# Recurrent layer: seven products per pair for heads 1 to 15, with weight sums made by DMA

**Profiler page.** The page is one execution under the profiler, slowest core; times in us unless marked ns, Lnnn a source line. Parts: engine busy times, 40 slices in busy tenths (PEclk is TensorE's granted clock), DMA queues, the critical chain, the costliest instruction groups (busy, mean ns, idle before and its releaser), DMA issues.

```text
span 2215.2 us, 41355 instructions
## 1 busy us (share of the span) xinstructions
PE 2186.1 (99%) x17137; PEld 2164.5 (98%) x17137; DVE 1678.4 (76%) x2790; ACT 1176.8 (53%) x1617; POOL 27.6 (1%) x46
## 2 busy tenths in 40 slices
PE   8999999999999999999999999999999999999999
PEld 7899999999999999999999999999999999999899
DVE  6888888888888888522467777777777777777776
ACT  6766666666666666422445445454444455445443
POOL 0000000000000000100000000000000000000000
PEclk9999999999999999999999999999999999999999
DMA  8433333333333336454422222222222222223453
GB/s 269 136 97 97 98 107 105 111 106 97 99 102 98 108 106 189 112 144 118 136 85 77 85 78 84 82 80 78 76 83 81 85 76 84 86 67 123 117 170 94
DMA packets 398481, 234.08 MB, mean 106 GB/s; under 512 B 9860, under 2 KB 379063, under 8 KB 398263
## 3 DMA queue, kind: packets, MB, share of 16 engines
q1 hardware_dynamic: 346230, 193.73, 30.4%
q10 hardware_dynamic: 52064, 37.71, 5.2%
HBM read 198.94 MB, written 32.46 MB: 104 GB/s over the span
## 4 chain that ended last, share of the span: by engine, by line
PE 90%; DVE 4%; ACT 3%; issue 1%; DMA 1%; ACTq 0%; SPq 0%; DVEq 0%
PE psum L753 44%; PE psum L961 27%; PE psum L1160 5%; PE psum L877 3%; PE psum L737 2%; ACT work L1204 1%; PE psum L852 1%; PE psum L800 1%; PE psum L826 1%; PE psum L836 1%; ACT act_hi L1204 1%; PE psum L923 1%; PE psum L902 1%; DVE w_lo L1754 1%; ACT w_hi L1204 1%
## 5 line engine op out<-in xcount | busy, mean ns | idle before, releaser
L753 PE MATMUL psum<-act_hi,w_hi 128*128 128x272 f32 x2876 | 609.4, 293 | 1.1 <-DVE act_lo L1846 0.8
L753 PE MATMUL psum<-act_lo,w_hi 128*128 128x272 f32 x2876 | 595.0, 288 | 0.0
L753 PE MATMUL psum<-act_hi,w_lo 128*128 128x272 f32 x2860 | 593.1, 289 | 0.0
L1204 ACT ACTIVATE w_hi<-w_raw 128x1024 fp32r<-128x1024 f32 (+1 forms) x358 | 372.9, 1051 | 399.0 <-PE psum L753 161.5
L753 PEld LDWEIGHTS psum<-act_hi,w_hi 128*128 128x128 f32 x2876 | 452.7, 189 | 2.4 <-DVE act_lo L1846 1.0
L753 PEld LDWEIGHTS psum<-act_lo,w_hi 128*128 128x128 f32 x2876 | 453.3, 189 | 0.0
L753 PEld LDWEIGHTS psum<-act_hi,w_lo 128*128 128x128 f32 x2860 | 448.7, 189 | 0.0
L1754 DVE TENSOR_TENSOR w_lo<-w_raw,w_hi 128x1024 fp32r<-128x1024 f32 x177 | 221.0, 1249 | 233.2 <-ACT w_hi L1204 232.8
L1204 ACT ACTIVATE work<-work 128x544 f32<-128x544 f32 (+6 forms) x336 | 235.0, 732 | 267.5 <-DVE work L2007 177.9
L961 PE MATMUL psum<-act_hi,w_hi 128*128 128x272 f32 x960 | 278.7, 290 | 1.8 <-DVE w_lo L1760 1.0
L961 PE MATMUL psum<-act_hi,w_lo 128*128 128x272 f32 x960 | 276.9, 288 | 0.0
(11 more groups left out here) (340 smaller groups left out, 3593.3 us busy)
## 6 DMA issues: line engine op xcount, KB each, us to landing
w_raw<-in_w_in SPq DMA_DIRECT2D x239, 512.0 KB, 4.1
w_raw<-in_w_out SPq DMA_DIRECT2D x62, 512.0 KB, 6.3
out<-work ACTq DMA_DIRECT2D x47, 256.0 KB, 4.5
x_residual<-work ACTq DMA_DIRECT2D x32, 272.0 KB, 4.0
work<-x_residual SPq DMA_DIRECT2D x32, 272.0 KB, 3.8
w_chain<-in_w_in SPq DMA_DIRECT2D x15, 512.0 KB, 4.5
full<-x_residual SPq DMA_DIRECT2D x8, 544.0 KB, 7.6
o_spill<-work ACTq DMA_DIRECT2D x15, 272.0 KB, 2.1
```

The source lines that it names most:

```text
L753: mm = pe.matmul(acc[par][:, j, :], at, a[:, k, j * HT:(j + 1) * HT], start=(k == 0 and n == 0), stop=(k == last and n == 2))
L1204: return nc.scalar.activation(out, in_, f, **kw)
```

**Old kernel.**

| | before |
|---|---|
| time, median of 3 runs | 2215.59 us |
| profiled execution, span | 2215.2 us |
| PE busy | 2186.1 us (99%) |
| DVE busy | 1678.4 us (76%) |
| ACT busy | 1176.8 us (53%) |
| POOL busy | 27.6 us (1%) |
| DMA moved | 234.08 MB, mean 106 GB/s |

**Computes.**

```python
for layer in range(2):
    h = rms_norm(x, norm_w[layer])
    a, b, c, g = split(h @ w_in[layer], 4)      # (T, 2048) @ (2048, 8192)
    if layer == 0:                              # stick-breaking attention
        o = stick_breaking(rms_norm(a, q_w), rms_norm(b, k_w), c)
    else:                                       # HGRN2, chunkwise
        logf = minimum(logaddexp(log(lb), log1p(-lb) + log_sigmoid(b)), 0)
        kk = (1 - lb) * sigmoid(-b)
        o = rms_norm(hgrn2(silu(a), kk, c, logf, S0), out_w)
    x = x + (o * silu(g)) @ w_out[layer]
```

**Patch.** Heads 1 to 15 of layer 1 get the seven products per pair as well: 14 pieces of 24 matmuls a head in place of 8 halves of 48. The four weight sums of each pair are not made by VectorE: GpSimd issues 128 DRAM-to-DRAM transfers of 960 KB (16 row chunks, 8 steps each, 64 of them with an accumulating add), paced over layer 0 by the count of finished pieces; layer 1 loads the finished sums as it does plain weights. The ring of these heads has three slots in place of four. VectorE combines the products from PSUM, and forms sums and differences of the activations once, during head 0. The mixer of a head is spread over 14 steps. ScalarE takes over the level-0 scores, the decays' differences and part of the gate arithmetic; finished heads are kept in DRAM and read back for the output projection. Where `rec_act` and `rec_dve` only have their stages moved they are not shown.

```diff
-OUT_BASE.append(LAYER_BASE[1] + IN_HALVES)
+OUT_BASE.append(LAYER_BASE[1] + HEAD_HALVES + ALL_PIECES)
+REC_PAIRS = 2 * (H - 1)
+SUM_CHUNKS = 2 * KH
+SUM_COLS = (H - 1) * P
+SUM_START = 4
 PLAIN = 3
...
+    sums_d = [[nc.dram_tensor(f"weight_sum_{t}_{i}", (KH * P, SUM_COLS), F32, kind="Internal").ap()
+               for i in range(4)] for t in range(2)]
     with ExitStack() as ctx:
         def sb(name, shape, dt=F32):
...
+        REC_B = [B11, T3, T2, None, B21, T4, B22]
+        def rec_slot(n):
+            return n % 3 if n < HEAD_HALVES else (n + 1) % 3
+        def rec_before(n):
+            if n < 3:
+                return LAYER_BASE[1] + n - 4
+            return LAYER_BASE[1] + {HEAD_HALVES: 6, HEAD_HALVES + 1: 7, HEAD_HALVES + 2: 5}.get(n, n - 3)
+        def rec_piece(h, s):
+            return HEAD_HALVES + (h - 1) * HEAD_PIECES + s
         def out_tiles(q):
             return 2 * (PLAIN + q)
...
+            def rec_load(n, src):
+                sp_eng.wait_ge(lo_ready, rec_before(n) + 1)
+                sp_eng.dma_start(w_raw[:, rec_slot(n)], src).then_inc(raw_loaded[rec_slot(n)], 16)
+            def rec_half(u):
+                rec_load(u, w_in_v[1][u % 2][:, :, (u // 2) * D:(u // 2) * D + P])
+            def rec_fast(h, s):
+                t, idx = s // PRODUCTS, s % PRODUCTS
+                if idx in (0, 4, 5):
+                    tile = FAST_TILES[t][(0, 0, 1)[(0, 4, 5).index(idx)]]
+                    src = w_in_v[1][0 if idx == 0 else 1][:, :, tile * D + h * P:tile * D + h * P + P]
+                else:
+                    src = sums_v[t][{1: 0, 2: 2, 3: 1, 6: 3}[idx]][:, :, (h - 1) * P:h * P]
+                rec_load(rec_piece(h, s), src)
...
+                    for u in range(HEAD_HALVES):
+                        rec_half(u)
+                    for i in range(3):
+                        sp_eng.wait_ge(sum_added[i], 16 * len(range(i, 8 * SUM_CHUNKS, 3)))
                     for h in range(1, H):
-                        for u in range(HEAD_HALVES):
-                            in_half(l, h, u)
+                        for s in range(HEAD_PIECES):
+                            rec_fast(h, s)
...
+            def weight_part(t, row, kh, rows):
+                at = FAST_TILES[t][row] * D + P
+                return w_in[1, kh * KH * P + rows.start:kh * KH * P + rows.stop, at:at + SUM_COLS]
+            def sum_step(step, c):
+                t, rows = c // KH, slice(c % KH * P, c % KH * P + P)
+                out = sums_d[t][(0, 1, 0, 1, 2, 2, 3, 3)[step]][rows, :]
+                src = (weight_part(t, 0, 0, rows), weight_part(t, 1, 0, rows), weight_part(t, 1, 0, rows),
+                       weight_part(t, 1, 1, rows), sums_d[t][1][rows, :], weight_part(t, 0, 0, rows),
+                       sums_d[t][2][rows, :], weight_part(t, 0, 1, rows))[step]
+                n = len(sum_number)
+                sum_number[step, c] = n
+                if n >= 3:
+                    pool.wait_ge(sum_added[n % 3], 16 * (n // 3))
+                if step >= 2:
+                    before = sum_number[(0, 0, 0, 1, 3, 4, 5, 6)[step], c]
+                    pool.wait_ge(sum_added[before % 3], 16 * (before // 3) + 16)
+                if step in (2, 3, 5, 7):
+                    ins = pool.dma_start(out, src, accum_op=ALU.add)
+                else:
+                    ins = pool.dma_start(out, src)
+                ins.then_inc(sum_added[n % 3], 16)
+            sum_number = {}
+            for slot in range(SUM_CHUNKS + 5):
+                for step, lag in enumerate((0, 0, 1, 1, 2, 3, 4, 5)):
+                    if 0 <= slot - lag < SUM_CHUNKS:
+                        pool.wait_ge(half_done, SUM_START + len(sum_number) * 3 // 2)
+                        sum_step(step, slot - lag)
...
+            def rec_product(h, s):
+                t, idx, n = s // PRODUCTS, s % PRODUCTS, rec_piece(h, s)
+                q = PAIRS_IN + 2 * (h - 1) + t
+                x, w_, y, z = fast_banks(t)
+                bank, fresh, r = (x, w_, y, z, x, w_, z)[idx], idx < 4, rec_slot(n)
+                if h == 1 and t == 0 and idx < 4:
+                    pe.wait_ge(evacuated, LAYER_TILES + 3 + idx // 2)
+                elif idx < 4:
+                    pe.wait_ge(fast_added, q * EVACS + (1, 5, 4, 6)[idx])
+                elif idx == 4:
+                    pe.wait_ge(prod_1_copied, q + 1)
+                else:
+                    pe.wait_ge(fast_added, q * EVACS + (EVACS + idx - 3))
+                if h == 1 and t == 0:
+                    if idx in (1, 2):
+                        pe.wait_ge(diff_lo_ready, REC_HI + 6 + idx)
+                    elif idx == 3:
+                        pe.wait_ge(rec_t1_lo, KH)
+                    elif idx == 5:
+                        pe.wait_ge(diff_lo_ready, REC_HI + 8 + 2)
+                pe.wait_ge(lo_ready, LAYER_BASE[1] + n + 1)
+                for k in range(KH):
+                    if idx == 3:
+                        b_hi, b_lo = rec_t1[0][k], rec_t1[1][k]
+                    else:
+                        b_hi, b_lo = [b[:, k, :] for b in REC_B[idx]]
+                    for m, (w, a) in enumerate(((w_hi, b_hi), (w_hi, b_lo), (w_lo, b_hi))):
+                        mm = pe.matmul(bank, w[:, r, k, :], a, start=fresh and k == 0 and m == 0,
+                                       stop=k == KH - 1 and m == 2, skip_group_check=True)
+                mm.then_inc(half_done, 1)
...
-                    first_stage(l, 0)
                     for h in range(0, H - 1):
-                        for u in range(HEAD_HALVES):
-                            in_half(l, h + 1, u)
-                            mixer_stage(l, h, u)
-                        first_stage(l, h + 1)
+                        for s in range(HEAD_PIECES):
+                            rec_product(h + 1, s)
+                            if s == 0:
+                                rec_turn_v(h)
+                            elif s % 2:
+                                rec_stage(h, s // 2)
+                    rec_turn_v(H - 1)
...
+            def rec_hi(n):
+                if n >= HEAD_HALVES + ALL_PIECES:
+                    hi(LAYER_BASE[1] + n, n - HEAD_HALVES - ALL_PIECES)
+                    return
+                slot = rec_slot(n)
+                act.wait_ge(half_done, rec_before(n) + 1)
+                act.wait_ge(raw_loaded[slot], 4 * (HEAD_HALVES + OUT_HALVES) + 16 * sum(rec_slot(i) == slot for i in range(n + 1)))
+                func(w_hi[:, slot], w_raw[:, slot], ACT.Copy).then_inc(hi_ready, 1)
+            def rec_prod_1(h, t):
+                q = PAIRS_IN + 2 * (h - 1) + t
+                act.wait_ge(half_done, LAYER_BASE[1] + rec_piece(h, PRODUCTS * t) + 1)
+                act.wait_ge((r_cum, gate_ready)[t], h + H * t)
+                func(Y[:, FAST_TILES[t][0], 0:HT], fast_banks(t)[0], ACT.Copy).then_inc(prod_1_copied, 1)
...
+            def put_0(h):
+                act.wait_ge(r_lev, h * NL + 1)
+                act.wait_ge(rec_rows_cleared, 1)
+                scores = M01.rearrange("p a (c x) -> p (a c) x", c=2)
+                dst = A[:, 0:SEQ].rearrange("p (n j) -> p n j", n=NB)
+                for b, (at, w) in enumerate(((0, 96), (96, 64), (160, 32))):
+                    rows = slice(32 * b, 32 * b + 32)
+                    ins = func(dst[rows, :, P - w:P], scores[rows, :, at:at + w], ACT.Copy)
+                    ins.then_inc(r_put_0, 1) if b == 2 else ch.done(ins)
...
+                    for b in range(5):
+                        n = P if b < NB else SAMPLE
+                        cols = slice(b * P, b * P + n)
+                        ins = func(kd[:, cols], cum[:, cols], ACT.Exp, scale=-1.0,
+                                   bias=cum[:, cols.stop - 1:cols.stop])
+                        ins.then_inc(r_kde, 1) if b == NB else ch.done(ins)
+                    if 0 < h <= O_KEPT:
+                        func(part_hi, gate_r, ACT.Copy).then_inc(rec_part_hi, 1)
...
+            def rec_lo(n):
+                if n >= HEAD_HALVES + ALL_PIECES:
+                    lo(LAYER_BASE[1] + n, n - HEAD_HALVES - ALL_PIECES)
+                    return
+                slot = rec_slot(n)
+                dve.wait_ge(hi_ready, LAYER_BASE[1] + n + 1)
+                dve.tensor_tensor(w_lo[:, slot], w_raw[:, slot], w_hi[:, slot].bitcast(F32), ALU.subtract
+                                  ).then_inc(lo_ready, 1)
+            def rec_fast_add(h, s):
+                t, idx = s // PRODUCTS, s % PRODUCTS
+                if idx < 2:
+                    return
+                q = PAIRS_IN + 2 * (h - 1) + t
+                r1, r2 = FAST_TILES[t]
+                x, w_, y, z = fast_banks(t)
+                c11, c12, c21, c22 = Y[:, r1, 0:HT], Y[:, r1, HT:T], Y[:, r2, 0:HT], Y[:, r2, HT:T]
+                def done(n):
+                    dve.wait_ge(fast_added, q * EVACS + (EVACS + n))
+                def put(out, a, b, op):
```

(111 more changed lines are left out.)

562 lines of the change are left out of this document (292 added, 270 removed).

**Forecast.** TensorE was taken to bound the recurrent layer before, VectorE (53.3 us a head against 52.3) after the change. 2215.6 - 51 us gained in fifteen heads + 10 us of charges = 2175 us, range 2140 to 2220.

**Outcome.** Run time went up by 8.4%.

| | before | after |
|---|---|---|
| time, median | 2215.59 us | 2401.48 us (5 runs, 2391.89 to 2413.65) |
| ratio | | 1.0839, 95% interval 1.0819 to 1.0858 |
| scan of head 0 starts | 1123.0 us | 1220.2 us |
| from there, per recurrent head | 58.4 us | 64.6 us |
| from the scan of head 15 to the end | 216.0 us | 222.7 us |

The kernel became 8.4% slower. The profiled execution is the slowest of the five. In the two profiled executions (2215.2 and 2411.9 us) the 196.7 us of difference split into 97.2 us before the first scan, 92.8 us in fifteen recurrent heads, and 6.7 us behind them. So the recurrent layer, which lost an eighth of its projection matmuls, did not merely gain less than hoped: it lost, and the attention layer, whose computation was not touched, lost about as much again.

What follows compares the result with a forecast made beforehand.

Steps and rivals of the forecast that it cites:

- a gain of 51 us in the recurrent layer: Recurrent layer: 3.4 us saved in each of 15 heads, 51 us gained in place of 91.
- some 10 us of losses: Charges against the gain: 8 us for stalls and 2 us for differences of activations made during head 0.
- TensorE's own work falls by 6.1 us a head to 52.3 us.: Recurrent heads: projection falls from 384 to 336 matmuls at 0.127 us; TensorE alone would gain the layer 91 us.
- VectorE needs 53.3 us a head.: Recurrent heads: 45.0 us plus 7.3 for low parts and 4.7 for combining, less 3.7 moved or merged away.
- I expect about 55 us a head: Recurrent heads: time per head, above VectorE's 53.3 us, with in-order work and waits on both other engines.
- Only three slots of look-ahead: Recurrent heads: look-ahead named among the reasons for about 55 us a head against VectorE's 53.3 us; no separate size.
- The transfers cost 8 us of stalls.: Attention layer: weight sums written beside it slow weight loads, but look-ahead hides most; 8 us charged.
- The price of the traffic: Attention layer: weight sums write 126 MB, wanting at least 440 us of all DMA engines, more where they accumulate.
- three slots at some 4 us a piece: Attention layer: this look-ahead hides most of the longer landing of weight loads that landed in 5.3 us.
- The strongest way to the other side: Attention layer: transfers delay weights of some 200 pieces about 0.5 us each, 100 us, about 2265 us; slower 0.12.
- 2 us for differences of activations made during head 0: Head 0: charge of 2 us for making the differences of activations there.

**Why the prediction was wrong.**

The forecast was 2175 us, a gain of 51 us in the recurrent layer less some 10 us of losses; measured were 2401 us. From the forecast to the profiled execution (2411.9 us) it is some 237 us: 144 in the fifteen heads (64.6 us each for 55), 87 ahead of the first scan (97.2 lost for 10) and 6.7 behind the heads. The main cause is twofold, and each half was reproduced by itself: an order of instructions that makes ScalarE and VectorE take turns in the recurrent layer (64.6 us a head in place of 58.4; moving only the low parts one step later brought it to 55.9), and contention of the weight-sum transfers with the weight loads of the attention layer (67.0 us when added alone to the kernel before, 93.2 us less when taken out of the kernel after).

- **TensorE's own work falls by 6.1 us a head to 52.3 us.** The removed matmuls are real (6176 recorded in fifteen heads where there were 6913). But this gain exists only while TensorE sets the pace, and it ceased to.

- **VectorE needs 53.3 us a head.** Right: 785.62 us in fifteen heads are 52.4 us. The low parts were priced at 1.221 us and measured 1.219, the combinations at 0.441 and 0.434.

- **"I expect about 55 us a head", 1.7 us above VectorE's work.** This is the first step that failed. It added up engine totals and put a small sum on the waits, without following the order of two queues through one step. ScalarE queues the high part of a piece behind exponentials that wait for VectorE; VectorE opens its next step with the low part of that piece. Each then idles while the other works: in a window of 600 us 87 us before VectorE's low parts, and 93 us before ScalarE's chief work for the mixer. VectorE had 12.2 us a head of idle time on top of 52.4 us of work, which makes the 64.6 us. The kernel before shows the same two waits in the same window, 87.0 us of VectorE and 120.2 us of ScalarE, but VectorE had 45.0 us of work in 58.4 us and TensorE never stood still: they cost nothing then. With 7.4 us a head more to do, they came on top.

- **"Only three slots of look-ahead" as the limit.** Refuted. A fourth slot with both parts made three pieces ahead left the head at 64.6 us; four slots with the low part made one step later took 56.6 us; three slots with that same order took 55.9 us. The ring's size is not what matters, the distance between the two queues is. With the order mended, the forecast of 55 us a head is nearly met, and 93% of VectorE's time is work.

- **The transfers cost 8 us of stalls.** This is the second step that failed, mis-sized by a factor of eight to twelve: 67.0 us alone on top of the kernel before, 93.2 us as the difference between the full change and the change without them. The price of the traffic was fair as a bandwidth (125.84 MB took 20.6% of 16 engines over 2411.9 us, 497 us). What failed was the overlap: that three slots at some 4 us a piece, 12 us at most, would hide most of the longer landing. The two kinds of traffic come in unequal packets: 125.84 MB in 14848 packets are 8.5 KB each, against 0.55 KB for the queue of the weight loads; by the queues' shares a packet of the sums holds an engine for 0.54 us and one of the weights for 0.03 us. The weight loads landed in 11.7 us in the median and 24.9 at worst, in place of 5.0 and 6.9, and a slot also has to wait for its high and low parts. The Trainium skill, "DMA: Bandwidth & Descriptors", section "Queues, rings and completion order", says that each engine takes turns between queues a whole packet at a time. The landing times agree with that, but no trace here shows the order inside an engine, nor that the page's packets are the ones counted here. The rival, that 0.92 to 0.95 of all engines' time is simply near full, was not separated from it: no run changed the size or the pace of the transfers. So the mechanism is argued; that the transfers cause the late loads is shown. One such late load holds the chain of waits of the full change for 19.68 us, and TensorE then stands for 8.55 us. First the chain, then TensorE's timeline:

```profile
535.62 19.68 DMA w_raw<-in_w_in
```

```profile
559.68 0.80 PE L896 MATMUL psum<-qk_hi,ones_r 128*128 128x512 f32 x1 [8.55 <-DVE qk_lo L2138]
```

- **"The strongest way to the other side": each of 200 pieces waits 0.5 us for its weights, 100 us in all, 2265 us.** Nearly the size of the attention layer's part (97.2 us), but a slower kernel was given a chance of 12%, and the recurrent half was on no list. With only the order mended, so with the contention left, the kernel took 2281.7 us, near that figure. Without transfers and with the order mended the kernel took 2195.83 us (four slots, one operand left out), so of the whole idea some 20 us are left as long as the sums cost nothing.

- **The granted clock.** It was not in the forecast. Over the recurrent heads its mean fell from 1.00 to 0.94, that is some 12% of the time at 1.2 GHz in place of 2.4. In one head (1503 to 1548 us) it was 0.50 soon after TensorE's waits of 2.48 and 3.4 us for the mixer (9 matmuls from 1516 to 1518 us at 0.50, 18 in the next 2 us at 1.00), and stayed at 1.00 after one of 1.79 us. It looks like an amplifier and was next to none in this layer: 28 extra matmuls ahead of one of these waits, without the transfers, lifted it from 0.94 to 0.97 and the head took 64.6 us in place of 64.9; mending the order brought it to 1.00 by itself. The Trainium skill, "TensorE: Matmul & The Clock Gate", section "HAM oscillation — how this bites in real kernels", tells of a kernel whose waits for data bring the clock down again and again, and charges it for that. The rows agree that the clock falls after waits, but here, where another engine sets the pace, what it cost was 0.3 us a head at most for the half that was tried. The attention layer differs, since TensorE set the pace there. From 210 to 810 us 599 matmuls fewer were done (4118 for 4717), which at 0.127 us is 76 us, but TensorE stood still for only 52 us. An estimate from these numbers is that most of the other 24 us, about a third of the loss in that stretch, is the lower clock (0.95); no run tried it.

What stays open: the 67.0 and 93.2 us for the same transfers differ, and runs of the full change scatter from 2391.89 to 2413.65 us, where the kernel before keeps within 2.4 us; how the late loads fall against the attention mixer was not followed. The profiled execution is the slowest of the five, and the time per head repeats, so the scatter probably lies in the attention layer. If all of it does, the fastest lost 97.2 - 21.8 = 75.4 us there, an estimate that brings the two sizes closer. The forecast charged 2 us for differences of activations made during head 0; with the transfers left out the first scan starts 4.0 us later than before, and what share of that is the differences is open. So is the cause of the 6.7 us behind the recurrent heads (11.7 us with the order mended).

**What to carry to other kernels.**

When a change fills an engine from 77% to near its limit, a sum of busy times is no longer a forecast: walk one period through the in-order queues of the two engines that feed each other, and ask of each wait what stands behind it. Where engine A makes the first half of an operand and B the second, let A run one step further ahead than B; the same distance for both kept them in lockstep here, at two pieces and at three. Traffic moved to the DMA engines is not free because their share stays below 1: small, urgent loads beside large packets must be priced by their landing time against the ring's depth.

**What was not expected of the hardware.**

A weight load of 512 KB took 5.0 us to land beside the kernel's other traffic (DMA share 0.35) and 11.1 to 11.7 us beside transfers of 960 KB that left the engines' total share at 0.92 to 0.95; at worst 25.9 us, five times its usual time. And some 3.6 us of additional matmuls per period raised the mean granted clock from 0.94 to 0.97 at no cost in time, since they ran in a wait.
